# Hybrid encoder layer on eight cores: odd tiles of x scaled by GpSimd, even tiles by VectorE

### Which function is being tuned?

```python
def rmsnorm(x, g, eps=EPS):
    xf = x.astype(jnp.float32)
    y = xf * lax.rsqrt(jnp.mean(xf * xf, axis=-1, keepdims=True) + eps)
    return (y * g.astype(jnp.float32)).astype(x.dtype)

h = rmsnorm(x, norm_g[l])
p = jnp.einsum("bsd,de->bse", h, w_in[l])        # 1024 -> 3584 columns
...                                              # split into a_val, a_glu, a_gate, q, k, v, b_gate
y_a = conformer_conv_branch(a_val, a_glu, ...) * jax.nn.silu(a_gate)
y_b = diff_attention_branch(q, k, v, ...) * jax.nn.silu(b_gate)
y = jnp.concatenate([y_a, y_b], axis=-1)
x = x + jnp.einsum("bse,ed->bsd", y, w_out[l])
return rmsnorm(x, final_norm_g)
```

### Which lines change?

GpSimd, which makes the row factors, also scales the odd tiles, each directly behind its row factor and into the second `xnb` buffer. VectorE keeps the even tiles, in the first buffer. TensorE's transposes wait on one of two semaphores by the parity of the tile, and the load of the cosine table waits on both.

```diff
--- before.py
+++ after.py
@@ -135,6 +135,7 @@
         sem("dve_" + n) for n in ("const", "xn", "hT", "u", "t1", "t2", "wc", "conv", "lnstat", "norm", "ya", "drain",
                                   "red", "res", "out")]
     s_fl, s_hb, s_fg = sem("act_finlast"), sem("dve_halfbias"), sem("dve_gain")
+    s_xnp = sem("pool_xn")
     s_mem, s_rs, s_add, s_cb, s_sq, s_hrs, s_tail = [
         sem("pool_" + n) for n in ("memset", "rs", "rope", "cb", "sq", "hrs", "tail")]
 
@@ -161,7 +162,7 @@
         pe.wait_ge(d_c0, 32)
         def transpose_x(t):
             b = t % 2
-            pe.wait_ge(s_xn, t + 1)
+            pe.wait_ge(s_xnp if t % 2 else s_xn, t // 2 + 1)
             if t >= 2:
                 pe.wait_ge(s_hT, t - 1)
             for dt in range(8):
@@ -490,7 +491,8 @@
 
         normalise(0)
         for t in range(1, NT):
-            normalise(t)
+            if t % 2 == 0:
+                normalise(t)
             evacuate_hT(t - 1)
         evacuate_hT(NT - 1)
 
@@ -668,6 +670,12 @@
             pool.wait_ge(s_rs, 2 * t + 1)
             pool.tensor_tensor(out=small[:, RS1 + t:RS1 + t + 1], in0=small[:, MS1 + t:MS1 + t + 1],
                                in1=small[:, MHALF:MHALF + 1], op=ALU.pow).then_inc(s_rs, 1)
+            if t % 2 == 1:
+                pool.wait_ge(s_rs, 2 * t + 2)
+                if t >= 3:
+                    pool.wait_ge(s_xtp, t - 1)
+                pool.tensor_scalar(out=xnb[:, 1, :], in0=xf[t][:], scalar1=small[:, RS1 + t:RS1 + t + 1], scalar2=None,
+                                   op0=ALU.mult).then_inc(s_xnp, 1)
             if t == 13:
                 load_slab(1)
         load_slab(2)
@@ -748,7 +756,8 @@
                          (lam4[:, 1, :], lk1.partition_broadcast(128)), (lam4[:, 2, :], lq2.partition_broadcast(128)),
                          (lam4[:, 3, :], lk2.partition_broadcast(128))):
             sp.dma_start(out=dst, in_=src).then_inc(d_const, 16)
-        sp.wait_ge(s_xn, 16)
+        sp.wait_ge(s_xn, 8)
+        sp.wait_ge(s_xnp, 8)
         sp.wait_ge(s_rms, 16)
         sp.dma_start(out=cosT[:], in_=c_cos).then_inc(d_cs, 16)
         sp.dma_start(out=sinT[:], in_=c_sin).then_inc(d_cs, 16)
```

### What did one profiled run look like?

The page is one execution under the profiler, slowest core; times in us unless marked ns, Lnnn a source line. Parts: engine busy times, 40 slices in busy tenths (PEclk is TensorE's granted clock), DMA queues, the critical chain, the costliest instruction groups (busy, mean ns, idle before and its releaser), DMA issues.

```text
span 599.0 us, 13395 instructions; the slowest of 8 cores (594.2 to 599.0 us)
## 1 busy us (share of the span) xinstructions
PE 562.8 (94%) x4880; PEld 307.1 (51%) x4880; DVE 241.6 (40%) x411; ACT 374.2 (62%) x501; POOL 167.1 (28%) x180
## 2 busy tenths in 40 slices
PE   1799999999999899999799999999999999999995
PEld 1354444444434344445456666666666666655442
DVE  1476121402657687495312222222222222235675
ACT  2564111233323222693579999999999999966544
POOL 2232000003998775100002223333333333230000
PEclk9999999999999999999979999999999999999999
DMA  8967945324000090004792000000000000032334
GB/s 163 289 219 129 225 68 107 58 48 71 1 1 1 1 139 3 1 1 115 214 210 98 2 3 2 3 1 2 3 1 2 3 2 2 2 106 106 141 142 176
DMA packets 14815, 42.86 MB, mean 72 GB/s; under 512 B 2848, under 2 KB 6944, under 8 KB 13472
## 3 DMA queue, kind: packets, MB, share of 16 engines
q1 hardware_dynamic: 11200, 30.40, 16.0%
q0 software_dynamic: 3264, 11.54, 12.1%
q10 hardware_dynamic: 288, 0.07, 0.1%
HBM read 43.04 MB, written 8.39 MB: 86 GB/s over the span
## 4 chain that ended last, share of the span: by engine, by line
PE 55%; ACT 34%; issue 6%; DMA 3%; ACTq 1%; DVE 1%; POOL 0%; DVEq 0%; POOLq 0%
ACT Eb L424 33%; PE PA L191 23%; PE PA L198 10%; PE PA L349 6%; PE PB L244 5%; PE PB L349 3%; DMA wsl<-w_in 3%; PE PB L310 1%; PE PB L207 1%; PE PB L279 1%; PE PA L279 1%; PE PB L168 1%; PE PA L292 1%; ACTq L423 1%; PE PB L250 1%
## 5 line engine op out<-in xcount | busy, mean ns | idle before, releaser
L424 ACT ACTIVATE Eb<-PA 128x1024 bf16<-128x1024 f32 x256 | 235.8, 1115 | 19.2 <-PE PA L292 18.9
L310 PE MATMUL PB<-Vg,Eb 128*128 128x129 bf16 x2048 | 162.4, 223 | 3.1 <-issue 2.8
L310 PEld LDWEIGHTS PB<-Vg,Eb 128*128 128x128 bf16 x2048 | 117.7, 98 | 57.9 <-issue 57.8
L191 PE MATMUL PA<-hT,wsl 128*128 128x512 bf16 x640 | 143.2, 379 | 0.0
L292 PE MATMUL PA<-QT,KT 64*128 64x256 bf16 x1024 | 101.7, 273 | 1.7 <-ACT Eb L424 1.1
L191 PEld LDWEIGHTS PA<-hT,wsl 128*128 128x128 bf16 x640 | 62.2, 98 | 75.0 <-issue 0.5
L587 DVE RECIPROCAL small<-PB 128x4 f32<-128x4 f32 x32 | 5.8, 183 | 161.1 <-PE PB L310 153.0
L198 PE MATMUL PA<-wsl,hT 128*128 128x512 bf16 x256 | 59.6, 387 | 4.9 <-DMA wsl<-w_in 3.5
L713 POOL TENSOR_TENSOR at_t<-at_o 128x512 f32<-128x512 f32 x16 | 16.6, 1038 | 155.4 <-DVE at_o L595 155.4
L292 PEld LDWEIGHTS PA<-QT,KT 64*128 64x128 bf16 x1024 | 36.3, 93 | 30.4 <-issue 3.6
L399 ACT ACTIVATE qbb<-PA 128x512 bf16<-128x512 f32 x32 | 19.1, 597 | 44.2 <-PE PA L191 44.2
(11 more groups left out here) (91 smaller groups left out, 539.5 us busy)
## 6 DMA issues: line engine op xcount, KB each, us to landing
xf<-x SPq DMA_DIRECT2D x16, 512.0 KB, 20.1
xr<-x SPq DMA_DIRECT2D x16, 512.0 KB, 9.5
out<-xr SPq DMA_DIRECT2D x15, 512.0 KB, 2.6
wsl<-w_in POOLq DMA_DIRECT2D x7, 1024.0 KB, 10.2
u<-uT SPq DMA_DIRECT2D x32, 64.0 KB, 4.2
wpw<-w_pw POOLq DMA_DIRECT2D x4, 512.0 KB, 13.0
wout<-w_out POOLq DMA_DIRECT2D x1, 2048.0 KB, 23.0
cosT<-c_cos SPq DMA_DIRECT2D x1, 1024.0 KB, 15.5
```

Source lines behind the costliest of these rows:

```text
L191: ins = pe.matmul(PA[:, g % 4, :], lhsT=wsl[:, slot, dt, col * 128:(col + 1) * 128], rhs=hT[:, dt, tc * 512:(tc + 1) * 512], start=(dt == ...
L310: ins = pe.matmul(PB[:, 2 * st + q2, j * 256:j * 256 + 129], lhsT=Eb[:, g % 3, j, kp * 256 + q2 * 128:kp * 256 + (q2 + 1) * 128], rhs=Vg[: ...
L424: act.activation(out=Eb[:, g % 3, :, :], in_=PA[:, 2 * (g % 2):2 * (g % 2) + 2, :], func=AF.Exp, scale=0.125).then_inc(s_e, 1)
```

### How fast was the old version?

| | us |
|---|---|
| median of 3 runs | 599.79 |
| lowest and highest | 595.77, 601.4 |
| the profiled execution | 600.0 |
| its span (slowest core, core 5) | 599.0 |
| spans of the 8 cores | 594.2 to 599.0 |
| TensorE busy | 562.8 (94%) |
| ScalarE busy | 374.2 (62%) |
| VectorE busy | 241.6 (40%) |
| GpSimd busy | 167.1 (28%) |

### What was expected?

TensorE was taken to set the pace in the first 57.57 us, about 2.2 to 2.6 us a tile. Small loop gains and a 0.4 us slab wait sum to about zero: 599.8 + 0.4 = 600.2 us, range 597 to 603.5.

### Faster or slower?

| | before | after |
|---|---|---|
| median of 4 runs, us | 598.92 | 606.96 |
| profiled execution, us | 600.0 | 605.43 |
| its span (slowest core), us | 599.0 | 604.4 |
| spans of the 8 cores, us | 594.2 to 599.0 | 599.1 to 604.4 |
| TensorE reaches the second slab, mean of the 8 cores, us | 56.79 | 64.19 |

What follows compares the result with a forecast made beforehand.

Steps and rivals of the forecast that it cites:

- the size of the scaling: GpSimd's scaling of an odd tile in the first 57.57 us: 2 x 0.61 = 1.2 us, from its cast of half the elements.
- the prediction's sum: GpSimd's work in the tile loop: about 3.3 us per pair of tiles, against about 4.8 that TensorE needs.
- the next row factor would not come late: GpSimd's row factors in the tile loop: not made late, having waited for ScalarE's sum about as long as the scaling takes.
- The part on VectorE: VectorE sheds eight scalings of 0.75 to 0.81 us; evacuation of even tiles starts some 0.9 us sooner, TensorE gains little.
- The load of the second slab: Issued behind tile 13's scaling, it moves by 1.3 us, lands at 58.0, and TensorE waits about 0.4 us.
- The rival that was named: VectorE holds GpSimd up: scaling 3 us, over 5 us a pair, about 606 us; chance of any slower result 0.08.

### Why was the prediction wrong?

**The outcome.** Forecast were 600.2 us, 597 to 603.5, and 88% for a time within 1%. Measured were 606.96 us against 598.92, ratio 1.0132 (1.0084 to 1.0181). The main cause: GpSimd's scaling of a 128x1024 tile takes 2.85 us, and GpSimd also makes the row factor of every tile, so that the next factors queue behind each scaling. With the scaling replaced by a 1.04 us copy (the row factor of the odd tiles left out), all waits and their order kept, the kernel took 601.6 us (ratio 1.0011), while with the 2.85 us scaling kept on GpSimd but its result unused (VectorE scaled all tiles), it took 608.63 us (ratio 1.0138); the kernel before took 600.6 us beside these two.

**The step that failed: the size of the scaling.** The sum put it at 1.2 us, twice the 0.61 us of a cast of half as many elements. As an estimate of a copy this was good: the copy took 1.04 us. But the change multiplies, with the instruction `tensor_scalar`. With the constant 1.0 for a factor, the same elements took 2.78 us, 2.7 times the copy, and with the column of factors 2.85. The price was taken from a row of the same engine and types and half the elements, but of another operation. Nearer rows stood in the same trace: GpSimd's multiplications of 128x512 by `tensor_tensor` took 1.04 and 1.16 us, which doubled gives an estimate of 2.1 to 2.3 us. With these the prediction's sum would have been about 4.2 to 4.4 us of work a pair, still below 4.8, so they would have warned without giving the loss.

The Trainium skill, in "GPSIMD Engine Reference", section "Engine selection", says that GpSimd does one-input operations roughly at line rate; by the 1.2 GHz of that page's section "Specifications", with one element of a partition in each cycle, an estimate is 0.85 us. The copy's 1.04 us is near it, the multiplication's 2.78 us is not, and the measurement decides.

**What followed from it.** The prediction gave GpSimd 3.3 us of work per pair of tiles against 4.8 that TensorE needs. With 2.85 us for 1.2 the same sum gives about 4.95 (of it 4.71 us are busy: 23.56 us in five pairs), more than the 4.81 us of the old pace, so that GpSimd sets the pace. The pace became 5.75 us a pair. Of the 0.8 us on top, VectorE's scaling accounts for 0.17 to 0.51 us a pair, by which a small instruction of GpSimd that met it was lengthened. In three of the five pairs GpSimd also waited 0.34 to 0.68 us for a sum of ScalarE, which makes each sum only after it has copied out an earlier tile's projection. The sum of work per engine, set against TensorE's, had no term for either. The prediction also held that the next row factor would not come late, as it waited for ScalarE's sum anyway. With the copy of 1.04 us this cost nothing that can be measured. With 2.85 us the sum of tile 8 was ready 1.5 us before GpSimd was done with the scaling of tile 7, and VectorE idled 3.03 us for the factor of tile 8.

**The part on VectorE was right and bought nothing.** The evacuation of an even tile no longer stands behind the scaling of the odd one. But that of an odd tile still stands behind the scaling of the next even one, whose factor now comes late, and TensorE's matmuls wait for that evacuation. With GpSimd's result unused, VectorE kept all its work, no tile came late from GpSimd, and the loss was the same (ratio 1.0138); so the queue of row factors is enough for the loss. What the late odd tiles would cost by themselves is not shown.

**The load of the second slab.** The prediction saw it move behind a scaling and priced this at 0.4 us. With the copy in place of the scaling TensorE waited 1.39 to 2.20 us for it on four of eight cores and not at all on the others, and came to the slab 0.8 us later in the mean; the direction was right, the four cores paid more, as the load itself took up to 11.7 us there. In the change itself it cost next to nothing: the load landed at 62.4 us on the slowest core, and TensorE got there at 63.83; only one of the eight cores waited for it, 0.31 us.

**The rival that was named.** The prediction's way to a slower end gave a scaling of 3 us, over 5 us a pair and 606 us, close to what came, and 8% was given to any time slower by over 1%. Its reason, VectorE holding the scaling up, is not what happened: the scaling took between 2849 and 2855 ns on all cores, and VectorE's scaling, which waits for the factor behind it, does not run beside it. VectorE held up only GpSimd's small instructions, as said above. So the time that came was close to this rival's by the length it named and not by its reason. That a long scaling makes GpSimd set the pace was seen correctly; the length was thought unlikely, from a price that had not been measured for this operation.

### What carries over to other kernels?

Price a moved instruction by a row of the same operation on the new engine, not by another operation on like tiles (here a copy took 1.04 us where the multiplication took 2.85); where there is none, give the missing price a wide range, and ask what the sum becomes at two or three times the estimate. Small instructions that wait on other engines cost more than their busy time, so a sum of work close to that of the engine that sets the pace is already a warning. An engine that is 28% busy can still set the pace when it makes small results that every tile needs: what counts is how long these queue behind the new work. Here the next row factors queued behind 2.85 us at every second tile, and a consumer's own order (scaling ahead of evacuation) passed the delay on to the tile before.

### What did the runs show of the hardware that was not expected?

- GpSimd's multiplication of 128x1024 f32 into bf16 by `tensor_scalar` takes 2.78 us with a constant and 2.85 us with a column of factors, its copy of the same elements 1.04 us. VectorE takes 0.75 us for the scaling. Of half the elements GpSimd's scaling takes 1.57 us, so by an estimate (the rest in proportion to the size) about 0.3 us do not depend on the size. Its multiplications of half the elements by `tensor_tensor`, with two inputs, took less, 1.04 us (into f32) and 1.16 us (into bf16). Whether that form would be faster on the tiles of x was not run.
- In the change, GpSimd's small instructions that began during VectorE's scaling were lengthened: the power on 128x1 took 0.98 us in place of 0.55 to 0.57, the multiply-add 0.36 to 0.70 us in place of 0.19 (slowest core).
- The scalings of GpSimd and VectorE can lengthen each other when they meet. Where GpSimd scaled only half of each odd tile, and VectorE the other half, its instruction took 1.57 us or, begun together with VectorE's at 42.42, 1.85 us (core 5):

```profile
37.54 1.57 POOL L679 TENSOR_SCALAR xnb<-xf,small 128x512 bf16<-128x512 f32 x1 [0.24 <-POOL small L673]
...
42.42 1.85 POOL L679 TENSOR_SCALAR xnb<-xf,small 128x512 bf16<-128x512 f32 x1 [0.24 <-PE PB L171]
```

  Where VectorE scaled all tiles and GpSimd's scaling of the odd ones went to a spare place, those of GpSimd's that began together with VectorE's took 3.39 us in place of 2.85, as this one (core 7):

```profile
22.62 3.39 POOL L676 TENSOR_SCALAR u<-xf,small 128x1024 bf16<-128x1024 f32 x1 [0.24 <-POOL small L670]
```

  VectorE's stayed at 0.75:

```profile
22.62 0.75 DVE L482 TENSOR_SCALAR xnb<-xf,small 128x1024 bf16<-128x1024 f32 x1
```

  Later in that run a scaling of VectorE began at 40.71, 0.43 us after one of GpSimd's, and took 1.23 us. The Trainium skill, in "SBUF — State Buffer", section "Who interferes with whom", says that the two share a pair of ports and that, when VectorE's instruction is in a mode that uses both ports, which a `tensor_scalar` can enter, the one that comes second is fully blocked for the whole of the first. The trace agrees that the second takes longer; but VectorE's ended at 41.94 and GpSimd's ran to 43.13, so here it was not blocked to the end.
